# The order of gate units, state products and outputs in the mixing part of a macaron encoder step

**Profile.** How to read it: one execution, slowest core, us unless ns; L and a number is a source line. 1 busy time by engine, 2 the same in 40 slices (tenths; PEclk the granted TensorE clock), 3 DMA queues, 4 the chain that set the end, 5 groups by cost and what they waited for, 6 DMA issues and landing times.

```text
span 1076.4 us, 13710 instructions; the slowest of 8 cores (1067.9 to 1076.4 us)
## 1 busy us (share of the span) xinstructions
PE 1032.7 (96%) x5544; PEld 889.0 (83%) x5544; DVE 552.4 (51%) x976; ACT 223.1 (21%) x372; POOL 122.8 (11%) x231
## 2 busy tenths in 40 slices
PE   6999999999999999999999999999886997899997
PEld 5888888888888888888888888888676997899997
DVE  7353555456555567747577364346942972322202
ACT  6331111111111201112021120233443011220000
POOL 6300000056000000000000000024344300000000
PEclk9999999999999999999999999999988878999999
DMA  8032022111111131615416257110287927968880
GB/s 260 20 102 59 20 59 59 49 51 35 63 40 59 40 79 45 115 62 99 83 48 114 59 98 219 40 59 28 71 265 214 284 51 222 334 215 285 282 276 23
DMA packets 50078, 123.46 MB, mean 115 GB/s; under 512 B 9824, under 2 KB 23648, under 8 KB 49248
## 3 DMA queue, kind: packets, MB, share of 16 engines
q1 hardware_dynamic: 48288, 120.21, 39.4%
q10 hardware_dynamic: 1728, 2.38, 0.6%
HBM read 112.77 MB, written 11.89 MB: 116 GB/s over the span
## 4 chain that ended last, share of the span: by engine, by line
PE 89%; DVE 5%; issue 2%; DMA 2%; ACT 1%; SPq 0%; POOL 0%; DVEq 0%; POOLq 0%; ACTq 0%
PE bank L318 23%; PE bank L320 22%; PE bank L319 22%; PE bank L1306 8%; PE bank L1332 4%; PE bank L919 3%; PE bank L1216 2%; DVE z_parts_sb L408 1%; PE bank L1247 1%; PE bank L1032 1%; DMA x_reg_sb<-x 1%; DVE ta_sb L574 1%; DMA y_dram<-tb_sb 1%; PE bank L1099 1%; PE bank L1102 1%
## 5 line engine op out<-in xcount | busy, mean ns | idle before, releaser
L318 PE MATMUL bank<-z_parts_sb,split_parts_sb 128*128 128x512 f32 x736 | 289.4, 393 | 8.1 <-DVE z_parts_sb L408 6.1
L320 PE MATMUL bank<-z_parts_sb,split_parts_sb 128*128 128x512 f32 x736 | 287.2, 390 | 0.0
L319 PE MATMUL bank<-z_parts_sb,split_parts_sb 128*128 128x512 f32 x736 | 287.2, 390 | 0.0
L318 PEld LDWEIGHTS bank<-z_parts_sb,split_parts_sb 128*128 128x128 f32 x736 | 138.7, 188 | 41.1 <-DVE z_parts_sb L408 7.3
L320 PEld LDWEIGHTS bank<-z_parts_sb,split_parts_sb 128*128 128x128 f32 x736 | 138.7, 188 | 29.3
L319 PEld LDWEIGHTS bank<-z_parts_sb,split_parts_sb 128*128 128x128 f32 x736 | 138.8, 189 | 28.1
L318 PE MATMUL bank<-hid_parts_sb,split_parts_sb 128*128 128x512 f32 x336 | 131.0, 390 | 0.2 <-DVE z_parts_sb L299 0.2
L320 PE MATMUL bank<-hid_parts_sb,split_parts_sb 128*128 128x512 f32 x336 | 130.7, 389 | 0.0
L319 PE MATMUL bank<-hid_parts_sb,split_parts_sb 128*128 128x512 f32 x336 | 130.7, 389 | 0.0
L560 DVE TENSOR_TENSOR acc_reg_sb<-acc_reg_sb,bank 128x512 f32<-128x512 f32 x128 | 86.0, 685 | 49.4 <-PE bank L320 48.8
L299 DVE TENSOR_TENSOR split_parts_sb<-raw_reg_sb,split_parts_sb 128x1024 fp32r<-128x1024 f32 x67 | 82.5, 1242 | 52.7 <-ACT split_parts_sb L294 52.0
(11 more groups left out here) (269 smaller groups left out, 1083.7 us busy)
## 6 DMA issues: line engine op xcount, KB each, us to landing
raw_reg_sb<-w_prefix SPq DMA_DIRECT2D x70, 512.0 KB, 4.1
z_own_sb<-w_own SPq DMA_DIRECT2D x68, 512.0 KB, 5.9
hid_own_sb<-w_own SPq DMA_DIRECT2D x35, 512.0 KB, 5.6
tables_dram<-x_reg_sb SPq DMA_DIRECT2D x12, 512.0 KB, 6.6
x_reg_sb<-x SPq DMA_DIRECT2D x8, 512.0 KB, 12.0
x_reg_sb<-x SPq DMA_DIRECT2D x2, 2048.0 KB, 14.6
tables_dram<-taps_dram SPq DMA_DIRECT2D x32, 64.0 KB, 3.5
hid_own_sb<-tables_dram SPq DMA_DIRECT2D x1, 2048.0 KB, 10.1
```

The lines of the kernel that those rows point to most:

```text
L318: nc.tensor.matmul(out, ll, rh_, start=first, stop=False)
L319: nc.tensor.matmul(out, lh, rh_, start=False, stop=False)
L320: return nc.tensor.matmul(out, lh, rl, start=False, stop=last)
```

**Timings so far.**

| what | us |
|---|---|
| median of 3 runs | 1076.22 (1075.43 to 1077.39) |
| span of the profiled execution, its slowest core (its own time: this core's span) | 1076.4 |
| spans of the 8 cores | 1067.9 to 1076.4 |
| TensorE busy | 1032.7 (96%) |
| VectorE busy | 552.4 (51%) |
| ScalarE busy | 223.1 (21%) |
| the mixing list on TensorE, from the first pool unit to the last gate | 813.68 to 893.7 |
| granted TensorE clock, 813 to 822 us | 1.00 of full |
| the same, 831 to 844, 844 to 855, 855 to 866 | 0.83, 0.84, 0.84 |
| the same, 871 to 877 | 0.54 |

**Computes.**

```python
def encoder_layer(x, h0_re, h0_im, hist, pos0, p):
    h = x + 0.5 * rms_norm(swiglu(rms_norm(x, p["ffn1_pre_g"]), p["ffn1_w_in"], p["ffn1_w_out"]), p["ffn1_post_g"])
    z = rms_norm(h, p["mix_pre_g"])
    proj = z @ p["w_in"] + p["b_in"]
    u_ssm, u_pool = proj[..., :D_SSM], proj[..., D_SSM:D_SSM + D_POOL]
    g_ssm, g_pool = jnp.split(jax.nn.sigmoid(proj[..., D_SSM + D_POOL:]), 2, axis=-1)
    y_ssm, s_re, s_im = s5_branch(u_ssm, ...)      # states scanned over time, y = gelu(C s + D u), y @ w_glu + b_glu
    y_pool = pool_branch(u_pool, hist, pos0, ...)
    merged = g_ssm * y_ssm + g_pool * y_pool
    h = h + rms_norm(merged @ p["w_out"], p["mix_post_g"])
    return h + 0.5 * rms_norm(swiglu(rms_norm(h, p["ffn2_pre_g"]), p["ffn2_w_in"], p["ffn2_w_out"]), p["ffn2_post_g"])
```

**Modification.** In the list of steps, gates 1, 2 and 3 go ahead of states 0. Behind the last y product (y 3) now stand gates 9 to 15, where gates 11 to 15 stood; gelu 3 follows y 3 at once, where gate 11 stood between them. Between the other steps there are fewer gates: one where there were two (gates 4, 5 and 6), and two ahead of y 3 (gates 7 and 8) where there were three. Every engine takes its order from this list. The order in which SyncE issues the loads stays.

```diff
 MIX_ORDER = [(what, int(i)) for what, i in (step.split() for step in """
-    pool 0, pool 1, pool 2, pool 3, gate 0, states 0, gate 1, ends 0, states 1, gate 2, gate 3, ends 1, y 0, states 2, gelu 0,
-    gate 4, gate 5, ends 2, y 1, states 3, gelu 1, gate 6, gate 7, ends 3, y 2, gate 8, gelu 2, gate 9, gate 10, y 3, gate 11,
-    gelu 3, gate 12, gate 13, gate 14, gate 15""".split(","))]
+    pool 0, pool 1, pool 2, pool 3, gate 0, gate 1, gate 2, gate 3, states 0, ends 0, states 1, gate 4, ends 1, y 0, states 2, gelu 0,
+    gate 5, ends 2, y 1, states 3, gelu 1, gate 6, ends 3, y 2, gelu 2, gate 7, gate 8, y 3, gelu 3, gate 9, gate 10, gate 11,
+    gate 12, gate 13, gate 14, gate 15""".split(","))]
```

**After the run.** The edit hardly moved the run time (-0.35%).

The changed kernel takes 1073.49 us, the kernel before 1077.29 us in the same runs (medians of 16 runs each); the ratio is 0.9965 with a 95% interval of 0.9957 to 0.9974, so 3.8 us were gained (2.8 to 4.6). In some executions the cores of one die are granted less clock and take longer; the ratio leaves those executions out, and the differences further down leave out those in which this befell cores 0 to 3. The forecast was 1070.5 us with a range from 1066 to 1075, against the 1076.2 us that stood there before.

What follows compares the result with a forecast made beforehand. TensorE sets the time, with gaps of 7.61 us before states 0 and 6.26 before the glu; the glu starting 5.4 us sooner, perhaps another microsecond in its first units, gave 1070.5 us, range 1066 to 1075.

Steps and rivals of the forecast that it cites:

- Three gates fit into the wait for the reload of u: TensorE ahead of states 0: three gates at 2.02 us each, 6.1 us, fit into its 7.61 us standstill.
- States 0 at full clock, and VectorE sooner by 1.7 + 0.8 us: Mixing part: states 0 ends 1.7 us sooner, three gate scalings less save VectorE about 0.8; ends 3 finishes at 874.7.
- y 3 ends at 878.2, its store goes out at 880.7: Last y product: ends near 878.2 instead of 882.66; without gate 11 ahead of gelu 3, store at 880.7 instead of 887.36.
- The same 7.60 us of flight for the store: Store of y 3: flight stays 7.60 us; with 7 us for the reload, y is there at about 895.3.
- Seven gates, one or two at low clock, behind which the glu starts: TensorE after y 3: gates 14.1 us, 1.3 per low-clock gate, pool product 2.02; ends 895.7 to 897, glu near 896.5.
- The first glu units run faster after a shorter wait: Start of the glu: with less idle ahead, its first units may save another microsecond.
- The rival told of, a low clock through the part up to 1079 us: Mixing part: fewer gates between y matmuls keep clock low, seven gates at 3.36 us, 1079; slower by over 0.2%: chance 0.08.

**Why the prediction was right, and which term was off.**

The forecast was a glu that starts 5.4 us sooner and a kernel of 1070.5 us, 5.7 under the 1076.2 known then. Measured were 4.25 us on the slowest core and 1073.5 us, 3.8 us under the 1077.3 of the kernel before.

**The main cause.** The glu needs all of y back from DRAM, and on seven of eight cores y came later than TensorE's own work ended. With the change VectorE released the last output product, y 3, 2.5 us sooner and fewer gates stood ahead of it, so it started at 874.86 us in place of 879.17. The last store of y went out at 880.6 us in place of 887.4, its reload could be issued at 890.5 in place of 895.0, and the glu started at 897.7 in place of 901.95, 4.25 us sooner in a span that is 4.3 us shorter. In the mean of eight cores the glu started 3.6 us sooner, 2.0 of them by a shorter wait for y and 1.6 by a sooner end of TensorE's own units, and the rest took the same 173 us. That the wait for y was the price is shown from another side: with the order of the kernel before and only five weight loads issued sooner, so that the store doesn't queue behind them, cores 0 to 3 gained 4.3 +- 1.5 us on one chip and 2.5 +- 0.8 on another. The reordering gained 2.7 +- 1.7 on the first of these.

Point by point:

- *Three gates fit into the wait for the reload of u.* Right: the wait shrank from 7.61 to 1.32 us. But TensorE didn't keep the 6 us. VectorE paces this part, and waits of 2.67, 1.79 and 2.51 us for it stood behind, where they were 0.50, 0.89 and none. All waits from the first pool unit to the pool product added up to 8.5 us on the slowest core, before to 9.0; the pool product started 2.2 us sooner there, most of it by more clock (0.89 granted in this part, before 0.85), and 1.6 in the mean.
- *States 0 at full clock, and VectorE sooner by 1.7 + 0.8 us.* States 0 took 1.97 us in place of 3.68, as forecast, and the last step of VectorE ahead of y 3 finished at 874.75 for a forecast of 874.7. Across eight cores, counted from the first pool unit, it came 2.3 us sooner. States 1, behind the new wait, went from 1.97 to 3.52 us, which the forecast had not seen; VectorE still came as forecast.
- *y 3 ends at 878.2, its store goes out at 880.7.* It was 878.5 and 880.6.
- *The same 7.60 us of flight for the store.* **This is the term that failed.** It took 9.80 us, and 7.9 in the mean of eight cores, before 5.5. A duration was carried over that is a queue: SyncE issues five loads of 512 KB around this time, and a store that goes out sooner finds more of them under way. Before, the last of them was issued 3.5 us ahead of the store, with the change 0.2 us behind it. Of 6.8 us won at the issue, 2.2 were lost on the way. With the change kept and the five loads issued sooner, the time from the store's issue to the reload's fell from 7.7 to 1.8 us in the mean of four cores.
- *Seven gates, one or two at low clock, behind which the glu starts.* None was: the granted clock from 878 to 890 was 1.00. A gate in a row of gates also costs less than the 2.02 us of a single row: four took 7.58 us, and the seven 13.1 for 14.1 forecast. The pool product ended near 893.5, not 895.7 to 897. It brought nothing on the slowest core, as y was not there: by the forecast the glu would start behind TensorE's own end, 0.4 to 1.7 us after y was back; it started behind y, which was back at 897.6 for a forecast of 895.3. On four of the eight cores TensorE's own end did come last. That the glu's start was only 1.2 us off is in part luck: TensorE's own end was put 2.2 to 3.5 us too late and the return of y 2.3 us too soon.
- *The first glu units run faster after a shorter wait.* They did, 16.45 us in place of 17.63. On the slowest core it was given back in the first units of the second FFN, 7.38 us in place of 6.33 for 40 matmuls, so behind the glu's start nothing was won.

The forecast took the change as one piece. It is two, and the traces show neither doing it alone. With the gates moved ahead of states 0 alone, y 3 stayed behind three gates, its store went out at 887.85 (887.09 before), the pool product started no sooner (894.4 for 893.9), and cores 0 to 3 gained 0.9 +- 0.9 and 2.1 +- 1.3 us on two chips; the second can't be told from the 2.7 +- 1.7 of the whole change on that chip. With the gates moved behind y 3 alone, y was back in time, but the first wait remained and the pool product moved from 893.9 to 898.6: 2.2 +- 0.7 us lost on one chip, nothing measurable on the other. The glu's start is the later of two things, and this half helps only one of them. The rival told of, a low clock through the part up to 1079 us, didn't come in the change; it showed with the gates behind y 3 alone, where the matmuls of y 3 took 1.05 us a group in place of 0.61 and the whole product 6.8 us in place of 3.5.

What stays open is whether the halves give more than their sum: on the chip that ran all three it was 2.7 +- 1.7 us against 2.6, and the whole kernel's 3.8 us were timed where all eight cores had about 0.98 of the clock. The halves put together aren't quite the change either: the change has a gate ahead of y 0 and two directly ahead of y 3, they would have none and one. Open too is what the order is worth once the loads go out sooner: with the loads moved in both kernels it gained 1.0 +- 1.0 us on one chip and lost 1.3 +- 1.4 on the other.

**What to carry to other kernels.**

Where a step waits for the later of two things, price both ends: filling a wait of TensorE is worth only what the other end allows, and a filled wait behind which another engine sets the pace opens again as several small ones. The flight of a small store that other loads surround is no constant; look at what was issued in the microseconds ahead of it, and issue large loads that are early anyway sooner, before reordering compute: one line moved in SyncE's list was worth at least as much here as the whole new order (4.3 +- 1.5 us against 2.7 +- 1.7 on one chip). A change of several moves can hold one that loses by itself, as the gates moved behind y 3 did, so time the parts as well.

**What the runs showed of the hardware.**

**A small store of one queue is held up by the loads of another.** The last store of y, 68 KB, is issued by ScalarE, the five loads of 512 KB by SyncE. The stretches of the changed kernel on core 3 (us from and to, length, busy time of PE, PEld, DVE, ACT and POOL with their instructions, granted clock, DMA share, GB/s):

```profile
878.00:882.00 4.00, 4.00 (x36) 4.00 (x36) 1.73 (x6) 1.13 (x4) 0.00 (x0) 1.00 0.60 87
882.00:886.00 4.00, 4.00 (x37) 4.00 (x36) 0.60 (x2) 0.82 (x2) 0.00 (x0) 1.00 0.97 272
886.00:890.00 4.00, 4.00 (x37) 4.00 (x36) 0.74 (x3) 0.82 (x2) 0.00 (x0) 1.00 0.97 324
890.00:894.00 4.00, 3.53 (x31) 3.33 (x29) 0.89 (x4) 0.82 (x2) 0.00 (x0) 1.00 0.33 44
```

The DMA engines are full from 882 to 890 and fall to 44 GB/s from 890 on, and the store, issued at 880.60, lands at 890.40. The loads, issued from 878.35 to 880.80, take 6.4 to 11.7 us to land; three have landed ahead of the store and two land after it, at 891.2 and 892.5. The Trainium skill, page "DMA: Bandwidth & Descriptors", section "Queues, rings and completion order", says that SyncE's and ScalarE's queues run on the same 16 engines and that the write that raises the semaphore lands only after every earlier write of that engine, across its queues. The runs agree in the flight, though no row shows which write of which engine the store waited for: it was 9.80 us with the loads around it, 1.6 us on cores 0 to 3 of the kernel before with the loads issued sooner, and 1.6 to 2.2 with the change and the loads sooner. On one core of the kernel before, where the store happened to go out 7.9 us behind the last load, it was 2.2 us as well.

**A core that doesn't wait may be given less clock.** With the change and the five loads issued sooner, the glu followed TensorE's own work without a wait on cores 0 to 3, and all four ran most of it at a granted clock of 0.81, between the two levels of 1.2 and 2.4 GHz: 31 matmuls took the time of 37. On core 1 the clock was 1.00 from 889 to 893, 0.81 from 897 to 905 and 1.00 again from 909 to 913, with TensorE busy all along. The Trainium skill, page "TensorE: Matmul & The Clock Gate", Part 1, tells of a limiter to 13/16 of the clock once three cores of a die run dense matmuls. The 0.81 agrees with its level. Whether its condition was met can't be read here, as the times of each core are counted from its own first instruction. The lower clock doesn't come with every core that doesn't wait: cores 0, 1, 2 and 7 of the changed kernel, with its loads where they were and all eight cores at about 0.98 in the mean, ran the same units in 14.83 us each at 1.00, and so did two cores of the kernel with three gates moved behind y 3, on the same chip as the slower ones.
